# A decoder pair on one core: which engine adds, exponentiates and evacuates in the stick-breaking attention

### What does this kernel compute?

```python
def stick_breaking_attention(q, k, v):
    # z = q.k/sqrt(dh); A[t,s] = sigmoid(z[t,s]) * prod_{s<j<t} (1 - sigmoid(z[t,j])), s < t
    def block(args):
        i, qi = args
        qpos = i * BLOCK_Q + jnp.arange(BLOCK_Q)
        mask = kpos[None, :] < qpos[:, None]
        z = jnp.einsum('bhqd,bhkd->bhqk', qi, kf) * scale
        log_beta = jax.nn.log_sigmoid(z)
        log_one_minus = jnp.where(mask, jax.nn.log_sigmoid(-z), 0.0)
        after = lax.cumsum(log_one_minus, axis=3, reverse=True) - log_one_minus
        weights = jnp.where(mask, jnp.exp(log_beta + after), 0.0)
        return jnp.einsum('bhqk,bhkd->bhqd', weights, vf)
```

### Which lines change?

The three steps behind the scan of each unit are dealt out anew. The add of `zb` and the scanned `W5` moves from DVE to POOL, two steps behind the unit's start as before. The `exp` is done by ACT on `Lb` in SBUF, in place, ahead of the transposes and two steps behind the unit's start; it used to be done on bank 6 in PSUM behind the transposes, four steps behind. The transposed weights leave bank 6 by a plain copy on DVE, four steps behind. A semaphore `s_w` between ACT and PE is new, and `s_sum` now leads from POOL to ACT.

```diff
--- before.py
+++ after.py
@@ -325,8 +325,8 @@
     qk_c, sv_c, fv_c, h_a, h_v, h_p, fl_v, fl_a, fl_p = (
         sem(n) for n in ("qk_c", "sv_c", "fv_c", "h_a", "h_v", "h_p", "fl_v", "fl_a", "fl_p"))
     s_mk = sem("s_mk")
-    s_qk, s_z, s_ab, s_ln, s_sc, s_sum, s_tr, s_ev, s_pv = (
-        sem(n) for n in ("s_qk", "s_z", "s_ab", "s_ln", "s_sc", "s_sum", "s_tr", "s_ev", "s_pv"))
+    s_qk, s_z, s_ab, s_ln, s_sc, s_sum, s_w, s_tr, s_ev, s_pv = (
+        sem(n) for n in ("s_qk", "s_z", "s_ab", "s_ln", "s_sc", "s_sum", "s_w", "s_tr", "s_ev", "s_pv"))
     x_qk, x_mx, x_ex, x_tr, x_ea, x_ev, x_pv, x_nv = (
         sem(n) for n in ("x_qk", "x_mx", "x_ex", "x_tr", "x_ea", "x_ev", "x_pv", "x_nv"))
     o_c, o_sq, o_sc, o_tr, o_hi, o_lo = (sem(n) for n in ("o_c", "o_sq", "o_sc", "o_tr", "o_hi", "o_lo"))
@@ -692,7 +692,7 @@
 
             def turn(u):
                 wd = 128 * (s_units[u][0] + 1)
-                w.wait_ge(s_sum, u + 1)
+                w.wait_ge(s_w, u + 1)
                 take(6)
                 for k in range(wd // 128):
                     op = across(6, k, Lb[u % 5][:, k * 128:(k + 1) * 128])
@@ -1306,12 +1306,19 @@
                 w.wait_ge(s_ln, 2 * u + 2)
                 v.tensor_tensor_scan(nr[:, 0:wd][:, ::-1], nr[:, 0:wd][:, ::-1], L[:, 0:wd][:, ::-1], 0.0, ALU.add,
                                      ALU.subtract).then_inc(s_sc, 1)
-                w.wait_ge(s_sc, u + 1)
-                v.tensor_tensor(L[:, 0:wd], zb[u % 3][:, 0:wd], nr[:, 0:wd], ALU.add).then_inc(s_sum, 1)
+
+            def evac(u):
+                wd = 128 * (s_units[u][0] + 1)
+                w.wait_ge(s_tr, u + 1)
+                if u >= 2:
+                    w.wait_ge(s_pv, u - 1)
+                v.tensor_copy(PT2[u % 2][:, 0:wd], ps[6][:, 0:wd]).then_inc(s_ev, 1)
 
             for u in range(37):
                 if 2 <= u < 34:
                     sums(u - 2)
+                if 4 <= u < 36:
+                    evac(u - 4)
                 if u < 32:
                     parts(u)
                 if u in (15, 23, 31):
@@ -1791,20 +1798,17 @@
                 a.activation(L[:, 0:wd], L[:, 0:wd], ACT.Ln, bias=col("one")).then_inc(s_ln, 1)
 
             def weights(u):
-
-                wd = 128 * (s_units[u][0] + 1)
-                w.wait_ge(s_tr, u + 1)
-                if u >= 2:
-                    w.wait_ge(s_pv, u - 1)
-                a.activation(PT2[u % 2][:, 0:wd], ps[6][:, 0:wd], ACT.Exp).then_inc(s_ev, 1)
+                L, wd = Lb[u % 5], 128 * (s_units[u][0] + 1)
+                w.wait_ge(s_sum, u + 1)
+                a.activation(L[:, 0:wd], L[:, 0:wd], ACT.Exp).then_inc(s_w, 1)
 
             for u in range(37):
                 if u < 32:
                     copy(u)
                 if 1 <= u <= 32:
                     logs(u - 1)
-                if 4 <= u < 36:
-                    weights(u - 4)
+                if 2 <= u < 34:
+                    weights(u - 2)
                 if u in (15, 23, 31):
                     out_norm_high((u - 15) // 8, 0, "gsb", 6)
                 if u >= 5 and (u - 5) % 8 == 7:
@@ -2146,6 +2150,12 @@
 
         def stick():
             for u in range(37):
+                if 2 <= u < 34:
+                    wd = 128 * (s_units[u - 2][0] + 1)
+                    L, nr, z = Lb[(u - 2) % 5], W5[(u - 2) % 3], zb[(u - 2) % 3]
+                    w.wait_ge(s_sc, u - 1)
+                    w.wait_ge(fl_p, 2)
+                    g.tensor_tensor(L[:, 0:wd], z[:, 0:wd], nr[:, 0:wd], ALU.add).then_inc(s_sum, 1)
                 if u in (13, 21, 29):
                     out_norm_scale((u - 13) // 8)
                 yield
```

### What did one profiled run look like?

One profiled execution on the slowest core, in us unless ns is written; L12 is line 12 of the kernel. 1 busy time (PEld: TensorE's weight loads), 2 busy tenths in 40 slices (PEclk: granted clock), 3 DMA queues, 4 the chain that ended last, 5 costly groups with the idle time before them and its releaser, 6 DMA issues.

```text
span 1686.1 us, 19261 instructions
## 1 busy us (share of the span) xinstructions
PE 1626.7 (96%) x7582; PEld 1286.9 (76%) x7582; DVE 876.7 (52%) x1401; ACT 644.0 (38%) x1106; POOL 338.7 (20%) x286
## 2 busy tenths in 40 slices
PE   5999998988999999999999999999999999999998
PEld 4566787766767788888888887786788888888886
DVE  5446555367457555434442324477564677777222
ACT  4332223355445433332332222366553444444222
POOL 3443205364012116111110205011103300000000
PEclk9999999999999999999999999999999999999999
DMA  6211112211221323232223332321102223222322
GB/s 233 63 63 40 48 55 85 80 62 51 74 65 50 113 88 100 88 100 99 89 99 101 99 90 78 104 63 51 51 2 87 89 89 98 93 95 88 125 91 72
DMA packets 39222, 139.52 MB, mean 83 GB/s; under 512 B 4331, under 2 KB 4971, under 8 KB 38940
## 3 DMA queue, kind: packets, MB, share of 16 engines
q1 hardware_dynamic: 39132, 138.29, 25.2%
HBM read 136.14 MB, written 2.10 MB: 82 GB/s over the span
## 4 chain that ended last, share of the span: by engine, by line
PE 84%; DVE 6%; POOL 4%; ACT 3%; issue 2%; DMA 1%; SPq 0%; POOLq 0%; DVEq 0%; ACTq 0%
PE ps L387 81%; PE ps L390 3%; POOL sqs L2101 2%; POOL sqt L2099 1%; DVE raw L1056 1%; DVE wlo L863 1%; ACT whi L1482 0%; DVE T L1089 0%; DMA wraw<-in_ws 0%; DVE tp L1051 0%; DMA x<-in_x 0%; DVE sd L962 0%; DVE raw L1043 0%; ACT tp L1601 0%; DVE st L1095 0%
## 5 line engine op out<-in xcount | busy, mean ns | idle before, releaser
L863 DVE TENSOR_TENSOR wlo<-wraw,whi 128x1024 fp32r<-128x1024 f32 (+2 forms) x220 | 271.7, 1239 | 441.5 <-ACT whi L1482 440.9
L387 PE MATMUL ps<-hThi,whi 128*128 128x512 f32 x1128 | 453.4, 402 | 1.7 <-DVE skT L1387 0.9
L387 PE MATMUL ps<-hThi,wlo 128*128 128x512 f32 x1128 | 439.7, 390 | 0.0
L387 PE MATMUL ps<-hTlo,whi 128*128 128x512 f32 x1128 | 439.4, 390 | 0.0
L1482 ACT ACTIVATE whi<-wraw 128x1024 fp32r<-128x1024 f32 (+2 forms) x244 | 252.0, 1037 | 479.3 <-PE ps L387 465.2
L387 PEld LDWEIGHTS ps<-hThi,whi 128*128 128x128 f32 x1128 | 211.9, 188 | 57.5 <-issue 16.2
L387 PEld LDWEIGHTS ps<-hTlo,whi 128*128 128x128 f32 x1128 | 212.1, 188 | 45.0 <-issue 3.6
L387 PEld LDWEIGHTS ps<-hThi,wlo 128*128 128x128 f32 x1128 | 211.8, 188 | 44.9
L387 PE MATMUL ps<-whi,hThi 128*128 128x512 f32 (+1 forms) x224 | 90.2, 402 | 6.8 <-DVE wlo L863 6.8
L387 PE MATMUL ps<-wlo,hThi 128*128 128x512 f32 (+1 forms) x224 | 85.3, 381 | 0.0
L387 PE MATMUL ps<-whi,hTlo 128*128 128x512 f32 (+1 forms) x224 | 85.3, 381 | 0.0
(11 more groups left out here) (322 smaller groups left out, 2564.2 us busy)
## 6 DMA issues: line engine op xcount, KB each, us to landing
wraw<-in_ws SPq DMA_DIRECT2D x236, 512.0 KB, 3.5
x<-in_x SPq DMA_DIRECT2D x4, 512.0 KB, 6.7
x<-in_x SPq DMA_DIRECT2D x1, 2048.0 KB, 8.5
out<-ys SPq DMA_DIRECT2D x8, 256.0 KB, 2.2
dec<-in_dec SPq DMA_DIRECT2D x1, 1024.0 KB, 14.6
wraw<-in_ws SPq DMA_DIRECT2D x4, 256.0 KB, 2.6
vec<-in_vec SPq DMA_DIRECT2D x1, 788.0 KB, 4.8
w<-in_w SPq DMA_DIRECT2D x1, 512.0 KB, 12.8
```

Source lines behind the costliest of these rows:

```text
L387: return t.matmul(o, l, r, start=first, stop=last)
L863: v.tensor_tensor(wlo[h][:, 0:width(i)], wraw[h][:, 0:width(i)], whi[h][:, 0:width(i)].bitcast(F32), ALU.subtract).then_inc(lo_done[h], 1)
```

### How fast was the old version?

| what | value |
|---|---|
| median of 3 runs | 1688.8 us (1687.88 to 1689.51) |
| span of the profiled execution | 1686.1 us |
| PE busy | 1626.7 us (96%) |
| DVE busy | 876.7 us (52%) |
| ACT busy | 644.0 us (38%) |
| POOL busy | 338.7 us (20%) |
| the stick-breaking stage | about 1085 to 1212 us of the span |

### Faster or slower?

Slower: a run takes 0.53% more time than it did.

| | before | after |
|---|---|---|
| median | 1688.8 us (1687.9 to 1689.5) | 1697.5 us (1695.6 to 1699.7) |
| ratio after / before | | 1.0053, 95% interval 1.0042 to 1.0065 |
| span of the profiled execution | 1686.1 us | 1698.5 us |

The change makes the kernel 8.8 us slower. The time is lost in the stick-breaking stage. To compare the same work I take the stretch from the first score matmul of the stage to the first copy of `fv`: 1077.5 to 1215.4 us before, 1080.7 to 1227.8 us after.

A forecast was written before the change was run, and what follows sets the result against it. PE was taken to bound the kernel, busy 119.6 of 127 us and idle 7.5, all the change could win. 5 us won against 4 to 5 lost gave no change that counts, 1689.0 us, range 1684 to 1697 us.

The forecast's parts named there:

- its own work is 2.1 us a step, which just hides them: Stick-breaking stage: ACT, in order, now waits for scan and add; its 79.0 us over 37 steps was to hide them.
- The gain of 5 us: Stick-breaking stage: removing PE's 5.3 us wait on ACT's exp out of bank 6, and ACT's transpose wait; 3 to 5 us won.
- The collisions of VectorE and GpSimd: Stick-breaking stage: POOL's 26 us of adds give DVE some 8 us more work, half where nearly full; 3 to 4 us lost.
- The strongest other side: Stick-breaking stage: DVE's copy and ACT's exp waits lock engines in step, 0.3 us lost in 32 steps, 1698 us; slower 0.32.

### Why was the prediction wrong?

The change moves an add from VectorE to GpSimd, has ScalarE do the exp in SBUF two steps behind a unit's start, ahead of TensorE's transposes, and lets VectorE copy the transposes out of PSUM. I forecast 1689.0 us, no change, in a range of 1684 to 1697; the kernel took 1697.5 us against 1688.8, 8.8 us slower.

**The main cause is the place of the exp in ScalarE's order.** ScalarE takes its instructions in order, and the exp stands in the very step in which VectorE scans the unit and GpSimd adds it. ScalarE waited 28.7 us for the add, in 20 of the 32 units, and what stood behind the exp was late: weight roundings that VectorE and then TensorE need, score copies, the copy that frees TensorE's bank of values. With the exp one step later and nothing else altered, that wait fell to 2.6 us, and the kernel was only 2.5 us slower than before: 6.3 of the 8.8 us are due to that place (each kernel set against the one before on its own chip). The other way round, with the add on GpSimd alone the kernel was 0.4 us slower than before (1689.3 us), and with a bare wait for it put behind the exp in each of ScalarE's steps 6.1 us slower (1694.7 us). The place costs this much only with the add on GpSimd: with the add left on VectorE, the exp one step later won 0.7 us. The Trainium skill's page "PSUM — Partial Sum Buffer", section "Engine vs sequencer instructions", calls the queues of ScalarE, VectorE and GpSimd strictly first in, first out; the bare wait, which held up weight roundings for 5.2 us, agrees.

**The failed step: "its own work is 2.1 us a step, which just hides them."** I divided ScalarE's busy time by the number of steps and compared a mean with the sum of a scan and an add. From that I took it that ScalarE would not wait. The mean hides what counts. The scan does not start when ScalarE starts its step; it starts when VectorE gets to it, behind a first pass that is itself late or stretched, a bank copy or a weight slot. The add took 0.90 us on average and up to 1.42, where VectorE's took 0.57. In the trace of the changed kernel one scan stood behind a weight slot of 1.23 us, and the exp waited 1.79 us for the add that followed. Nor does the add start when the scan ends: once it stood behind 3.82 us of GpSimd's own multiplies, and the exp waited 2.29 us. There was no step of slack left for either.

**The gain of 5 us did not come.** I took away TensorE's wait of 5.3 us on the exp out of PSUM. That wait was for the bank, and the engine that now empties the bank inherited it: TensorE waited 6.0 us for VectorE's copy. With exp and copy dealt out anew but the add left on VectorE, the kernel was 5.8 us slower, and still 5.1 with the exp a step later, VectorE being busy 108 of 142 us and TensorE waiting 8.1 us for the copy. So the exp ahead of the transposes and the copy on VectorE are together a cost; that it is the copy is what the wait says, and no run moved the copy alone. What the 2.5 us are that stay when the changed kernel has its exp a step later (the copy, the collisions, the 3.4 us at the lower clock) the runs do not separate. The sum was also not made of its own terms: I had counted 3 to 5 us won and 3 to 4 lost, and wrote 5 won and 4 to 5 lost. With the terms as counted it comes to 1687 to 1690 us, so this did not decide the outcome.

**The collisions of VectorE and GpSimd were foreseen, and about sized.** I put them at 8 us of work for VectorE. Its busy time in the stage rose by 6.9 us (96.0 to 102.9), although the copies take 15.1 us where the adds took 18.2, so the collisions are some 10 us. Idle adds of the same sizes, which nobody waits for, stretched VectorE's work by 16.6 us and the kernel by 5.7. The idle adds ran 37.3 us and the change's own 28.7, so that run shows what collisions can cost, and not their share of the 8.8 us. With the add moved alone, 15.4 us of collisions were paid for by the 18.2 us that VectorE was spared: it cost 0.4 us, within the interval of no change. The Trainium skill's page "SBUF — State Buffer", section "Who interferes with whom", says that a VectorE instruction with two inputs in SBUF contends with a GpSimd instruction that reads SBUF; the trace agrees, with 0.77 us a piece for the first pass, which reads two inputs and took 0.52 before. The same section lists tensor_scalar among the instructions that can enter a two-port mode and contend then; the trace agrees with that too, with a tensor_scalar of 0.35 us that took 1.16 beside an add.

**The clock was not in the sum at all.** Of the 9.2 us that the stage grew in the profiled execution, 4.1 are TensorE standing idle, and 5.1 are the same 698 matmuls and transposes running slower: for 10.2 us the granted clock was 1.2 GHz instead of 2.4, in two stretches, behind windows in which TensorE was busy 0.52 and 0.76 of 3 us. With the exp a step later 3.4 us were at the lower clock. The Trainium skill's page "TensorE: Matmul & The Clock Gate", section "Part 1: The HAM clock gate", ties the two levels to how busy TensorE has recently been; the trace agrees, though not every gap drops the clock: with the bare wait TensorE idled 13.4 us in the stage, and in the kernel before it was once busy only 1.21 of 3 us, and the clock stayed full in both.

The strongest other side that the forecast named was that VectorE's copy waits for TensorE and ScalarE's exp for VectorE and GpSimd, so that the engines lock in step at 0.3 us a step and take 1698 us. Its time came out, and the second of its two waits is the one that the runs show to be most of the loss. The first, of VectorE's copy for TensorE, was 4.9 us, and it grew to 6.9 us in the faster kernel with the exp one step later. I gave this side too little weight because I compared a mean with a sum of means.

### What carries over to other kernels?

In a loop that is pipelined over several in-order engines, ask of every instruction whether its input was finished at least one step earlier; one that is issued in the step in which its input is made can stop everything behind it, however much spare time the engine has on average. Ask of a wait for a buffer whether it goes away or only changes hands when another engine does the emptying; here it went to VectorE, the busiest engine of the stage after TensorE, and grew from 5.3 to 6.0 us. When work goes to GpSimd, count both what VectorE is spared and what it loses to collisions, and find out which of the two is larger by running the move alone.

### What did the runs show of the hardware?

- Short idle spells of TensorE can come with a larger loss to the clock: in the profiled execution 4.1 us more idle time came with 5.1 us lost to the lower clock, and with the idle adds 1.0 us more idle time with 6.8 us at the lower clock, which cost 3.4 us. It is not a fixed rate: the kernel with the bare wait had 4.7 us more idle time than before and none at the lower clock.
- 32 adds on GpSimd (37.3 us of its time) that share no data with the rest of the kernel made VectorE's 32 first passes take 32.1 us instead of 16.7. Work that nobody waits for can still cost time: the kernel took 5.7 us more.
- Which of VectorE's instructions pays for the collisions depends on what the add lies beside. In the changed kernel it was the first pass (24.6 us instead of 16.7; the second 12.5 instead of 10.3), with the add moved alone the second (22.4 us; the first 19.0).
